# A second v block that accumulates in its own PSUM banks, and layer norm sums that move to bank 1

## The chip, the core and the metric

The kernel runs on one core of a Trainium2 chip. The metric is the device time of one execution in microseconds; lower is better. In what follows PE is the matmul engine (TensorE), DVE the vector engine, ACT the scalar engine, SP the engine that issues most of the loads. PSUM is the memory that PE writes: eight banks of 512 float32 values in each of 128 partitions.

## What is computed

One layer of a hybrid diffusion backbone on 128 context tokens and 256 latent tokens with 1024 features. Only the part around the change matters here:

```python
h  = rms_norm(x, norm1_g) * (1 + mod[:, 1]) + mod[:, 0]
u  = h @ w_in                                  # q, k, v (512 columns each), fourier, conv, gates
q, k, v, uf, uc, ug = split(u, cuts)
oa = attention(q, k, v) @ w_attn_o             # neighbourhood attention for latent tokens
of = fourier_mix(uf, w_fnet)
z  = a * sigmoid(gt)                           # a, gt = the halves of uc
z  = depthwise_conv(z, conv_dw, width 31) + conv_b
oc = silu(layer_norm(z, conv_ln_g, conv_ln_b)) @ w_conv_o
merged = g0 * oa + g1 * of + g2 * oc
x  = x + mod[:, 2] * (merged @ w_out)
# then rms_norm, a hierarchical mixture of experts, the final norm
```

The v columns and the layer norm of the convolution are both computed in the same stretch of the program.

## The kernel before

Each engine has its own program, written out by hand; engines meet by semaphores only. The order of the middle part is one list, WINDOW, that PE, ACT and DVE each walk from front to end, taking from each entry what is theirs. An engine that waits holds everything behind it in its own program.

A projection is cut into chunks of 512 or 1024 weight values per partition. Weights arrive by DMA in a ring of six slots (`raw`), and ACT makes the rounded high part of a chunk (`w_hi`, L526), DVE the rest (`w_lo`, L536, semaphore `lo_ready`). PE multiplies high by high, low by high and high by low: three matmuls at lines L1565, L1566 and L1567 for each piece. The v columns come in two blocks of 256, and each block in two chunks that hold the two halves of the 1024 features. So this text says v0a and v0b for the first block, v1a and v1b for the second. A v chunk is 36 matmuls into three banks (one for each 128 tokens) at 256 columns each, `token_chunk`; the b chunk adds to what the a chunk left there. When a b chunk is done (`chunk_done`), DVE copies the three banks to `v_tok` (L1198) and raises `v_ready`.

Between the chunks of WINDOW stand pieces of other work. On PE these are the `mod` slots (L1603, 16 recorded matmuls each, numbered 19 to 23 here), transposes, and the two sums of the layer norm: `ln` 1 multiplies the convolution's result `acc` by a matrix of ones (L1711; semaphore `ln_mean`), and `ln` 3 does so with its squares `csq` (L1716; `ln_var`). The first has to wait for `conv_step`, that is, for all 62 taps of the convolution, which DVE computes seven at a time between its other work (L1150). After the first sum DVE takes the mean off (L1162), ACT squares (L759), and after the second sum ACT takes the root (L762).

In this stretch PE's program reads: v0a, mod 19, a transpose of the context keys, v0b, a turn of mod rows, mod 20, v1a, mod 21, ln 1, v1b, mod 22, ln 3, mod 23, then the first attention scores (`score` 0, L1666), a turn, and the first gate chunk `g1` 0.
DVE's program in the same stretch reads: split of chunk v1b, copy of the keys, 7 taps, copy of v0, a split, the last 6 taps, another split, the centring of `ln` 2, copy of v1, a split.

Both v blocks are accumulated in banks 0 to 2, so v1a waits until v0 has been copied; the layer norm sums go to bank 5, in which the turned cached keys stood before (`ck_ready` says that ACT has copied them to `ckT`). The scores of the attention go to banks 3 and 4, the transposed probabilities to 5 and 6.

Of the kernel before, what the change touches and what calls it, by code (L numbers as in the profile page):

```python
# [23 lines left out]
ACT = mybir.ActivationFunctionType  # L24
# [15 lines left out]
CW, CK = 256, 31  # L40
PAD = CK // 2
ZW = PAD + NCTX + PAD + NLAT + PAD
CO = ZW - 2 * PAD
# [76 lines left out]
    return s + 1 + (RING_M if s < AGAIN else 0)  # L120

TAPS_PER_CHUNK = 7

UNITS = 3 * PAIRS

# [66 lines left out]
def build(nc, x_prompt, x_sample, cache_k, cache_v, small_rows, w_mod, w_in, rpb, w_attn_o, w_fnet, conv_dw,  # L192
# [3 lines left out]
    with ctx:  # L196
# [27 lines left out]
        ones = R.tile("ones", [P, P])  # L224
# [14 lines left out]
        eps_t = R.tile("eps_t", [P, 1])  # L239
# [26 lines left out]
        v_tok = Rx.tile("v_tok", [P, NT, HEADS * HD])  # L266
        ckT = Rx.tile("ckT", [P, PAIRS, P])
        cv_tok = Rx.tile("cv_tok", [P, HEADS, HD])
        bias = Rx.tile("bias", [P, HEADS, NDR, GRID_W])
# [22 lines left out]
        acc = Rc.tile("acc", [P, 2, CO])  # L292
        csq = Rc.tile("csq", [P, 2, CO])
        crs = Rc.tile("crs", [P, CO])
# [66 lines left out]
        ps = ctx.enter_context(nc.psum_tensor("ps", [P, 8, 512], F32))  # L361
# [309 lines left out]
        def _(act):  # L671
# [83 lines left out]
            def ln_act(stage):  # L755

                if stage == 2:
                    act.wait_ge(ln_centred, 1)
                    act.activation(csq[:], acc[:], ACT.Square).then_inc(ln_sq, 1)  # L759
                elif stage == 3:  # L760
                    act.wait_ge(ln_var, 1)
                    act.activation(crs[:], ps[:, 5, 0:CO], ACT.Sqrt, bias=eps_t[:, 0:1], scale=1.0 / CW).then_inc(ln_std, 1)  # L762
                elif stage == 6:
                    act.wait_ge(ln_out, 1)
                    act.activation(csq[:], acc[:], ACT.Tanh, scale=0.5).then_inc(ln_tanh, 1)
                elif stage == 7:
                    act.wait_ge(silu_ready, 1)
                    for at, o in ((0, 0), (LAT0, NCTX)):
                        w = NCTX if o == 0 else NLAT
                        act.activation(cv_hi[:, :, o:o + w], acc[:, :, at:at + w], ACT.Copy, scale=0.5)\  # L770
                            .then_inc(cv_hi_ready, 1)
# [17 lines left out]
            for what, n in WINDOW:  # L789
                if what == "chunk":  # L790
                    kind, j, part = CHUNKS[n]
# [228 lines left out]
        def _(dve):  # L1020
# [134 lines left out]
            def ln_dve(stage):  # L1155

                if stage == 0:
                    conv_taps(2 * CK)
                elif stage == 2:
                    dve.wait_ge(ln_mean, 1)  # L1160
                    for a in range(2):
                        ins = dve.scalar_tensor_tensor(out=acc[:, a, :], in0=ps[:, 5, 0:CO], scalar=-1.0 / CW,  # L1162
                                                       in1=acc[:, a, :], op0=ALU.mult, op1=ALU.add)
                    ins.then_inc(ln_centred, 1)
                elif stage == 4:
                    dve.wait_ge(ln_std, 1)
                    link(dve.reciprocal(crs[:], crs[:]))
                elif stage == 5:
                    dve.wait_ge(ln_centred, 1)
                    dve.wait_ge(ln_sq, 1)  # L1170
                    for a in range(2):
                        link(dve.tensor_tensor(acc[:, a, :], acc[:, a, :], crs[:], ALU.mult))
                    for a in range(2):
                        ins = dve.tensor_scalar(acc[:, a, :], acc[:, a, :], vec_t[:, V_LG + a:V_LG + a + 1],
                                                vec_t[:, V_LB + a:V_LB + a + 1], ALU.mult, ALU.add)
                        if a == 0:
                            link(ins)
                        else:
                            ins.then_inc(ln_out, 1)
                elif stage == 6:  # L1180
                    dve.wait_ge(ln_out, 1)
                    dve.wait_ge(ln_tanh, 1)
                    dve.scalar_tensor_tensor(out=acc[:], in0=csq[:], scalar=1.0, in1=acc[:], op0=ALU.add, op1=ALU.mult)\
                        .then_inc(silu_ready, 1)
                elif stage == 8:
                    for i, (at, o) in enumerate(((0, 0), (LAT0, NCTX))):
                        w = NCTX if o == 0 else NLAT
                        dve.wait_ge(cv_hi_ready, i + 1)
                        dve.scalar_tensor_tensor(out=cv_lo[:, :, o:o + w], in0=acc[:, :, at:at + w], scalar=0.5,
                                                 in1=cv_hi[:, :, o:o + w].bitcast(F32), op0=ALU.mult, op1=ALU.subtract)\  # L1190
                            .then_inc(cv_ready, 1)

            for what, n in WINDOW:
                if what == "chunk":
                    kind, j, part = CHUNKS[n]
                    if kind == "v" and part == 1:
                        dve.wait_ge(chunk_done, n + 1)
                        dve.tensor_copy(v_tok[:, :, 256 * j:256 * j + 256], ps[:, 0:3, 0:256]).then_inc(v_ready, 1)  # L1198
                    split_to(n + 4)
                elif what == "taps":  # L1200
                    if conv_n == 0:
# [360 lines left out]
        def _(pe):  # L1562
# [142 lines left out]
            def ln_pe(stage):  # L1705

                if stage == 1:
                    pe.wait_ge(ck_ready, 1)
                    pe.wait_ge(conv_step, 2 * CK)
                    for a in range(2):  # L1710
                        ins = pe.matmul(ps[:, 5, 0:CO], ones[:], acc[:, a, :], start=a == 0, stop=a == 1)  # L1711
                    ins.then_inc(ln_mean, 1)
                elif stage == 3:
                    pe.wait_ge(ln_sq, 1)
                    for a in range(2):
                        ins = pe.matmul(ps[:, 5, 0:CO], ones[:], csq[:, a, :], start=a == 0, stop=a == 1)  # L1716
                    ins.then_inc(ln_var, 1)

            def short_chunk(i, bank, x_hi, x_lo, k0, kn):
# [7 lines left out]
            for what, n in WINDOW:  # L1727
                if what == "chunk":
                    kind, j, part = CHUNKS[n]
                    wait_lo(pe, n)  # L1730
                    if kind == "v":
                        if part == 0:
                            pe.wait_ge(k_ready, 4) if j == 0 else pe.wait_ge(v_ready, j)
                            pe.wait_ge(fn_ready, 2)
                        token_chunk(n).then_inc(chunk_done, 1)
                    elif kind == "uc":
                        if j == 0 and part == 1:
                            pe.wait_ge(u_ready, 1)
                        column_chunk(n, 3 + 2 * j + part, h_hi, h_lo).then_inc(chunk_done, 1)
                    else:  # L1740
                        if kind == "q":
                            pe.wait_ge(z_ready, 2) if j == 0 else pe.wait_ge(k_ready, part + 1)
                        else:
                            pe.wait_ge(q_ready, 2 * j + part + 1)
                        column_chunk(n, part, h_hi, h_lo).then_inc(chunk_done, 1)
# [30 lines left out]
                elif what == "ffeat":  # L1776

                    pe.wait_ge(z_ready, n + 1)
                    if n == 1:
                        pe.wait_ge(fn_ready, 1)  # L1780
                    for a in range(2):
                        ins = pe.matmul(ps[:, 2, 0:N], feat_w[:, a, :], z_cs[:, a, :], start=a == 0, stop=a == 1)
                    ins.then_inc(fnet_feat, 1)
                elif what == "score":
                    if n == 0:
                        pe.wait_ge(z_conv, 2)
                    score_unit(n)
                    if n == 0:
                        mod_turn(N_VEC - 1)
                elif what == "pv":  # L1790
                    pv_pair(n)
                elif what == "turn":
                    if n == 0:
                        pe.wait_ge(ln_std, 1)
                        pe.wait_ge(kout_ready, 1)
                    turn_unit(n)
                elif what == "fc":
                    i = chunk_at("fc", n // 4, n % 4)
                    wait_lo(pe, i)
                    if n == 0:  # L1800
                        pe.wait_ge(cv_ready, 2)
                    else:
                        pe.wait_ge(mg2_done, n)
                    short_chunk(i, 2, fn_hi, fn_lo, 0, 2)
                    short_chunk(i, 1, cv_hi, cv_lo, 2, 2).then_inc(chunk_done, 1)
                elif what in ("g1", "g2"):
                    i = chunk_at("g12", n, what == "g2")
                    wait_lo(pe, i)
                    g = 2 * n + (what == "g2")
                    if g >= 2:  # L1810
                        pe.wait_ge(gate_tanh, g)
                    elif g == 1:
                        pe.wait_ge(scale_ready, 2)
                    else:
                        pe.wait_ge(v_ready, 2)
                    column_chunk(i, 7 if g == 1 else 0, h_hi, h_lo).then_inc(chunk_done, 1)
# [409 lines left out]
```

## Time and profile before

| what | value |
|---|---|
| median of 3 runs | 648.44 us |
| lowest and highest of them | 647.53 and 648.80 us |
| the profiled execution's own time | 648.18 us |
| its span, from the first to the last instruction | 646.4 us |
| PE busy in the span | 607.9 us, 94% |
| DVE busy in the span | 320.1 us, 50% |
| mean granted clock of PE | 0.977 of full speed |

The 1.8 us between the time and the span lie outside of the instructions. All durations that follow are from that one execution. The granted clock is given as a share of 2.4 GHz: 1.00 is full speed, 0.50 is 1.2 GHz.

### The profile page before, as it was taken

Reading aid. Unit: us, or ns where it says so; the run is one execution under the profiler, and the core shown is the slowest. Engines: PE = TensorE matmul, PEld = TensorE weight load, DVE = VectorE, ACT = ScalarE, POOL = GpSimd, SP = SyncE. Lnnn points to the kernel's source line nnn. Section 1 sums busy time; section 2 is a strip of 40 time slices with the busy share of each in tenths; the row PEclk is TensorE's granted clock in tenths of the full one; section 3 lists DMA queues with packets and bytes.
Section 4 is the critical chain, followed back from the end, with each engine's and each line's share of the span. In section 5 each row is a group of like instructions: output and inputs, shape, how many; then the busy total and the mean of one; then the engine's idle time right before and its main releaser. Section 6 shows DMA issues by size and latency. Waiting matters only on the chain.

```text
span 646.4 us, 9206 instructions
## 1 busy us (share of the span) xinstructions
PE 607.9 (94%) x3498; PEld 428.3 (66%) x3498; DVE 320.1 (50%) x669; ACT 211.3 (33%) x408; POOL 22.9 (4%) x37
## 2 busy tenths in 40 slices
PE   2879999979999999999999999999999999999983
PEld 1577888868999999899988763444344444454342
DVE  1272369966867657264663734233433252233126
ACT  4282333115655445244431420222122212221122
POOL 1000024000000000000021100000000000000000
PEclk9979999979999999999999889999999999999988
DMA  8996888968009206445047929699999999999702
GB/s 331 387 345 232 286 317 285 310 194 232 2 1 269 67 2 186 141 131 195 1 131 268 382 69 363 255 330 410 421 410 379 407 420 411 391 392 417 284 3 97
DMA packets 84958, 164.09 MB, mean 254 GB/s; under 512 B 10404, under 2 KB 50744, under 8 KB 84920
## 3 DMA queue, kind: packets, MB, share of 16 engines
q1 hardware_dynamic: 82632, 162.49, 69.1%
q10 hardware_dynamic: 2288, 1.08, 0.6%
q8 instruction: 25, 0.41, 0.3%
q14 instruction: 13, 0.11, 0.1%
HBM read 161.46 MB, written 2.10 MB: 253 GB/s over the span
## 4 chain that ended last, share of the span: by engine, by line
PE 90%; DVE 4%; DMA 2%; ACT 2%; issue 2%; SPq 0%; ACTq 0%; DVEq 0%
PE ps L2037 18%; PE ps L1565 14%; PE ps L1567 13%; PE ps L1566 13%; PE ps L2062 9%; PE ps L1603 3%; PE ps L2019 1%; PE ps L2009 1%; PE ps L2010 1%; DMA raw<-w_mod 1%; DMA x_tok<-x_sample 1%; PE ps L1969 1%; PE ps L1912 1%; PE ps L2020 1%; PE ps L1683 1%
## 5 line engine op out<-in xcount | busy, mean ns | idle before, releaser
L1565 PE MATMUL ps<-h_hi,w_hi 128*128 128x384 f32 x288 | 100.7, 350 | 0.3 <-DVE w_lo L536 0.3
L1567 PE MATMUL ps<-h_hi,w_lo 128*128 128x384 f32 x288 | 97.4, 338 | 0.0
L1566 PE MATMUL ps<-h_lo,w_hi 128*128 128x384 f32 x288 | 97.2, 337 | 0.0
L536 DVE TENSOR_TENSOR w_lo<-raw,w_hi 128x1024 fp32r<-128x1024 f32 (+1 forms) x66 | 72.6, 1112 | 23.9 <-ACT w_hi L526 23.3
L2037 PE MATMUL ps<-raw,xp 128*64 128x512 f32 x320 | 73.9, 599 | 0.0
L526 ACT ACTIVATE w_hi<-raw 128x1024 fp32r<-128x1024 f32 (+1 forms) x66 | 61.6, 948 | 22.2 <-DMA raw<-w_in 19.8
L1565 PEld LDWEIGHTS ps<-h_hi,w_hi 128*128 128x128 f32 x288 | 54.1, 188 | 6.6 <-issue 4.9
L1566 PEld LDWEIGHTS ps<-h_lo,w_hi 128*128 128x128 f32 x288 | 54.1, 188 | 0.6 <-issue 0.5
L1567 PEld LDWEIGHTS ps<-h_hi,w_lo 128*128 128x128 f32 x288 | 54.1, 188 | 0.0
L2037 PEld LDWEIGHTS ps<-raw,xp 128*64 128x64 f32 x320 | 20.9, 136 | 37.8 <-issue 37.7
L1455 DVE SCALAR_TENSOR_TENSOR xT<-ps,modT,xT 128x128 f32<-128x128 f32 x80 | 28.0, 412 | 22.0 <-PE ps L2020 21.9
L1150 DVE SCALAR_TENSOR_TENSOR acc<-zpad,taps,acc 128x399 f32<-128x399 f32 x60 | 37.9, 704 | 0.0
L1476 DVE SCALAR_TENSOR_TENSOR s_e<-th_e,ps 128x256 f32<-128x256 f32 x16 | 6.7, 418 | 62.4 <-ACT th_e L944 62.4
L1490 DVE TENSOR_TENSOR y_lo<-ps,y_hi 128x1024 fp32r<-128x1024 f32 x15 | 18.4, 1225 | 36.2 <-ACT y_hi L961 36.2
L2062 PE MATMUL ps<-raw_m,hdT 128*64 128x512 f32 x128 | 30.9, 628 | 0.0
L1565 PE MATMUL ps<-w_hi,h_hi 128*128 128x256 f32 x72 | 23.1, 321 | 8.0 <-DVE w_lo L536 4.7
L2037 PE MATMUL ps<-raw_o,xp 128*64 128x512 f32 x64 | 29.2, 598 | 0.0
L961 ACT ACTIVATE y_hi<-ps 128x1024 fp32r<-128x1024 f32 x15 | 15.3, 1023 | 42.2 <-PE ps L2062 42.2
L1603 PE MATMUL ps<-raw,condp 128*32 128x256 f32 x384 | 26.4, 395 | 1.6 <-DMA raw<-w_mod 1.5
L944 ACT ACTIVATE th_e<-ps 128x256 f32<-128x256 f32 x16 | 6.1, 383 | 56.8 <-PE ps L2037 56.8
L1566 PE MATMUL ps<-w_lo,h_hi 128*128 128x256 f32 x72 | 22.2, 308 | 0.0
L1565 PE MATMUL ps<-mg_hi,w_hi 128*128 128x384 f32 x64 | 22.1, 345 | 0.0
(360 smaller groups left out, 1090.0 us busy)
## 6 DMA issues: line engine op xcount, KB each, us to landing
raw<-w SPq DMA_DIRECT2D x80, 512.0 KB, 7.5
raw<-w_mod SPq DMA_DIRECT2D x24, 1024.0 KB, 7.2
raw_m<-w SPq DMA_DIRECT2D x16, 1024.0 KB, 9.1
raw<-w_in SPq DMA_DIRECT2D x28, 512.0 KB, 6.8
raw_o<-w SPq DMA_DIRECT2D x16, 512.0 KB, 11.2
raw<-w SPq DMA_DIRECT2D x8, 1024.0 KB, 15.3
raw<-w_in SPq DMA_DIRECT2D x7, 1024.0 KB, 9.1
raw<-w_out SPq DMA_DIRECT2D x4, 1024.0 KB, 6.4
```

Of the source, the lines that this page charges most:

```text
L526: act.activation(cut_chunk(w_hi, kind, i % SPLIT), raw_chunk(kind, s % RING, part), ACT.Copy).then_inc(hi_ready, 1)
L536: eng.tensor_tensor(cut_chunk(w_lo, kind, i % SPLIT), raw_chunk(kind, s % RING, part), cut_chunk(w_hi, kind, i % SPLIT).bitcast(F32), ALU. ...
L961: act.activation(y_hi[:], ps[:, 2:4, :].rearrange("p a n -> p (a n)"), ACT.Copy).then_inc(y_hi_ready, 1)
L1150: ins = dve.scalar_tensor_tensor(out=acc[:, a, :], in0=zpad[:, a, t:t + CO], scalar=taps[:, a, t:t + 1], in1=acc[:, a, :], op0=ALU.mult, o ...
L1455: dve.scalar_tensor_tensor(out=xT[:, k, a:b], in0=ps[:, bank, a:b], scalar=modT[:, 40 + k, which:which + 1], in1=xT[:, k, a:b], op0=ALU.mu ...
L1490: dve.tensor_tensor(y_lo[:], ps[:, 2:4, :].rearrange("p a n -> p (a n)"), y_hi[:].bitcast(F32), ALU.subtract).then_inc(y_ready, 1)
L1565: pe.matmul(out, a_hi, b_hi, start=start, stop=False)
L1566: pe.matmul(out, a_hi, b_lo, start=False, stop=False)
L1567: return pe.matmul(out, a_lo, b_hi, start=False, stop=stop)
L1603: ins = pe.matmul(out[32 * q:32 * q + 32], condp[:, 2 * i + k, :], raw[:, s % RING, D * k + 256 * q:D * k + 256 * q + 256], start=i == 0 a ...
L2037: ins = pe.matmul(ps[rows, p % 2, :].rearrange("p (w c) -> p w c", w=2), xp[:, k, x], moe_slot(BUF[s + e2]).rearrange("p (w k c) -> p k w ...
L2062: ins = pe.matmul(ps[rows, 2 + half, :], hdT[:, a, rows], moe_slot(BUF[s + e2])[:, w], start=a == 0, stop=a == 1)
```

## The change

The second v block accumulates in banks 3 to 5, so it no longer waits for the copy of the first. It waits instead for the earlier users of banks 3 to 6, `ck_ready` and `z_conv`. The layer norm sums move from bank 5 to bank 1, so `ln` 1 waits for the copy of v0 (`v_ready` 1) where it waited for `ck_ready`. The first scores, which write banks 3 and 4, wait for the copy of v1 (`v_ready` 2) where they waited for `z_conv`.

```diff
+LN_BANK = 1
@@ ScalarE, ln 3
-  act.activation(crs[:], ps[:, 5, 0:CO], ACT.Sqrt, ...)
+  act.activation(crs[:], ps[:, LN_BANK, 0:CO], ACT.Sqrt, ...)
@@ VectorE, ln 2
-  ins = dve.scalar_tensor_tensor(out=acc[:, a, :], in0=ps[:, 5, 0:CO], ...
+  ins = dve.scalar_tensor_tensor(out=acc[:, a, :], in0=ps[:, LN_BANK, 0:CO], ...
@@ VectorE, chunk
   if kind == "v" and part == 1:
       dve.wait_ge(chunk_done, n + 1)
-      dve.tensor_copy(v_tok[:, :, 256 * j:256 * j + 256], ps[:, 0:3, 0:256]).then_inc(v_ready, 1)
+      dve.tensor_copy(v_tok[:, :, 256 * j:256 * j + 256], ps[:, 3 * j:3 * j + 3, 0:256]).then_inc(v_ready, 1)
@@ TensorE, ln 1 (ln 3: the bank alone)
   if stage == 1:
-      pe.wait_ge(ck_ready, 1)
+      pe.wait_ge(v_ready, 1)
       pe.wait_ge(conv_step, 2 * CK)
       for a in range(2):
-          ins = pe.matmul(ps[:, 5, 0:CO], ones[:], acc[:, a, :], start=a == 0, stop=a == 1)
+          ins = pe.matmul(ps[:, LN_BANK, 0:CO], ones[:], acc[:, a, :], start=a == 0, stop=a == 1)
@@ TensorE, chunk
   if kind == "v":
       if part == 0:
-          pe.wait_ge(k_ready, 4) if j == 0 else pe.wait_ge(v_ready, j)
-          pe.wait_ge(fn_ready, 2)
-      token_chunk(n).then_inc(chunk_done, 1)
+          pe.wait_ge(k_ready, 4) if j == 0 else pe.wait_ge(ck_ready, 1)
+          pe.wait_ge(fn_ready, 2) if j == 0 else pe.wait_ge(z_conv, 2)
+      token_chunk(n, 3 * j).then_inc(chunk_done, 1)
@@ TensorE, score
   if n == 0:
-      pe.wait_ge(z_conv, 2)
+      pe.wait_ge(v_ready, 2)
   score_unit(n)
```

No instruction moves on any engine; only what three of PE's instructions wait for is another. All lines behind the new constant stand one further down, so L1711 before is L1712 after. On PE, from mod 21 over the first sum of the layer norm to the start of v1b, the program before reads:

```order
L1603 MATMUL ps<-raw,condp 32x256 [waits raw_ready0]
L1603 MATMUL ps<-raw,condp 32x256 x7
L1711 MATMUL ps<-acc,ones 128x399 [waits conv_step,ck_ready]
L1711 MATMUL ps<-acc,ones 128x399
L1565 MATMUL ps<-w_hi,h_hi 128x256 [waits lo_ready]
```

and after:

```order
L1604 MATMUL ps<-raw,condp 32x256 [waits raw_ready0]
L1604 MATMUL ps<-raw,condp 32x256 x7
L1712 MATMUL ps<-acc,ones 128x399 [waits conv_step,v_ready]
L1712 MATMUL ps<-acc,ones 128x399
L1566 MATMUL ps<-w_hi,h_hi 128x256 [waits lo_ready]
```

The wait for the convolution (`conv_step`) stays where it was.

## Rows read from the trace of the kernel before

**Rows 1.** The page, part 4: shares of the chain that ended last, by engine.

```profile
PE 90%; DVE 4%; DMA 2%; ACT 2%; issue 2%; SPq 0%; ACTq 0%; DVEq 0%
```

**Rows 2.** Stretches: length, busy time by engine, granted clock, DMA share, GB/s.

```profile
130.57:133.83 3.26, 0.00 (x0) 0.03 (x1) 3.26 (x7) 2.00 (x2) 0.00 (x0) 0.80 0.84 250
133.83:139.30 5.47, 5.47 (x25) 5.47 (x26) 5.44 (x8) 0.00 (x0) 0.00 (x0) 0.50 0.91 263
139.30:151.10 11.80, 11.80 (x104) 8.35 (x103) 2.85 (x5) 3.27 (x4) 0.00 (x0) 1.00 0.43 118
...
170.00:190.00 20.00, 20.00 (x127) 18.38 (x126) 12.00 (x35) 9.25 (x25) 0.00 (x0) 1.00 0.00 1
```

**Rows 3.** PE in order of time, 112 to 172 us (start, duration, what).

```profile
118.82 0.39 PE L1565 MATMUL ps<-w_hi,h_hi 128*128 128x256 f32 x1
...
123.28 1.07 PE L1603 MATMUL ps<-raw,condp 128*32 128x256 f32 x16
...
129.50 1.07 PE L1603 MATMUL ps<-raw,condp 128*32 128x256 f32 x16
133.83 0.55 PE L1565 MATMUL ps<-w_hi,h_hi 128*128 128x256 f32 x1 [3.26 <-issue]
...
140.73 1.07 PE L1603 MATMUL ps<-raw,condp 128*32 128x256 f32 x16
141.73 1.61 PE L1711 MATMUL ps<-acc,ones 128*128 128x399 f32 x4
142.87 0.59 PE L1565 MATMUL ps<-w_hi,h_hi 128*128 128x256 f32 x1
...
147.58 1.07 PE L1603 MATMUL ps<-raw,condp 128*32 128x256 f32 x16
148.58 1.61 PE L1716 MATMUL ps<-csq,ones 128*128 128x399 f32 x4
...
151.12 0.49 PE L1666 MATMUL ps<-kT,qT 64*128 64x128 f32 x4
```

**Rows 4.** DVE in order of time, the same stretch.

```profile
127.22 1.22 DVE L536 TENSOR_TENSOR w_lo<-raw,w_hi 128x1024 fp32r<-128x1024 f32 x1
...
132.77 0.96 DVE L1198 COPY v_tok<-ps 128x768 f32<-128x768 f32 x1
...
134.77 3.37 DVE L1150 SCALAR_TENSOR_TENSOR acc<-zpad,taps,acc 128x399 f32<-128x399 f32 x6
138.04 1.23 DVE L536 TENSOR_TENSOR w_lo<-raw,w_hi 128x1024 fp32r<-128x1024 f32 x1
143.38 1.05 DVE L1162 SCALAR_TENSOR_TENSOR acc<-ps,acc 128x399 f32<-128x399 f32 x2 [4.11 <-PE ps L1711]
147.69 0.96 DVE L1198 COPY v_tok<-ps 128x768 f32<-128x768 f32 x1 [3.26 <-PE ps L1567]
```

**Rows 5.** The one copy to ckT (duration in ns, start in us).

```profile
L808 ACT ACTIVATE ckT<-ps x1: 598/598/598, 86.2 to 86.2; 128x512 f32<-128x512 f32 x1
```

**Rows 6.** SP's issues in order of time, the same stretch.

```profile
113.52 6.31 SPq L579 DMA_DIRECT2D raw<-w_mod  x3
```

**Rows 7.** PE in order of time, around its wait at 269 us.

```profile
270.32 0.41 PE L1565 MATMUL ps<-at_hi,w_hi 128*128 128x384 f32 x1 [1.22 <-issue]
```

**Rows 8.** Stretches around these two waits, columns as in group 2.

```profile
270.30:274.50 4.20, 4.18 (x24) 4.16 (x24) 1.70 (x3) 0.55 (x2) 0.00 (x0) 1.00 0.01 4
...
620.60:624.00 3.40, 3.40 (x10) 0.97 (x8) 0.00 (x0) 0.44 (x1) 0.00 (x0) 0.51 0.02 5
```

**Rows 9.** PE in order of time, around its waits at 617 us.

```profile
613.07 3.60 PE L2062 MATMUL ps<-raw,hdT 128*64 128x512 f32 x16
...
619.06 0.50 PE L2009 MATMUL ps<-y_hi,sel_eT 128*128 128x512 f32 x1 [2.01 <-DVE y_lo L1490]
...
620.19 5.35 PE L2062 MATMUL ps<-raw_m,hdT 128*64 128x512 f32 x16
```

**Rows 10.** ACT in order of time, the same stretch.

```profile
144.47 0.87 ACT L759 ACTIVATE csq<-acc 128x798 f32<-128x798 f32 x1 [11.85 <-DVE acc L1162]
```

More of the change, by code:

```diff
@@ L761, in ln_act @@
                     act.wait_ge(ln_var, 1)
-                    act.activation(crs[:], ps[:, 5, 0:CO], ACT.Sqrt, bias=eps_t[:, 0:1], scale=1.0 / CW).then_inc(ln_std, 1)
+                    act.activation(crs[:], ps[:, LN_BANK, 0:CO], ACT.Sqrt, bias=eps_t[:, 0:1], scale=1.0 / CW).then_inc(ln_std, 1)
                 elif stage == 6:
@@ L1161, in ln_dve @@
                     for a in range(2):
-                        ins = dve.scalar_tensor_tensor(out=acc[:, a, :], in0=ps[:, 5, 0:CO], scalar=-1.0 / CW,
+                        ins = dve.scalar_tensor_tensor(out=acc[:, a, :], in0=ps[:, LN_BANK, 0:CO], scalar=-1.0 / CW,
                                                        in1=acc[:, a, :], op0=ALU.mult, op1=ALU.add)
@@ L1715, in ln_pe @@
                     for a in range(2):
-                        ins = pe.matmul(ps[:, 5, 0:CO], ones[:], csq[:, a, :], start=a == 0, stop=a == 1)
+                        ins = pe.matmul(ps[:, LN_BANK, 0:CO], ones[:], csq[:, a, :], start=a == 0, stop=a == 1)
                     ins.then_inc(ln_var, 1)
```

## The prediction

> **What bounds the kernel now.** I read the page first, then the stretches with their granted clock, then PE and DVE in order of time where PE stops, and last the other places where PE stops. PE makes up 90% of the chain that ended last [rows 1]: what PE loses it loses for the kernel, unless it would have waited later anyway. From 139.30 us on the stretches show PE busy for their whole length: 11.80 of 11.80 us, and 20.00 of 20.00 us from 170 on, where the DMA engines even stand still (share 0.00) because the ring is full [rows 2]. So there is no later wait that would swallow a few microseconds won at 130 us, and no stream of loads that sets the pace there: slots of the ring come free as PE and DVE use them up, so an earlier PE also issues the next loads earlier.
>
> The stretch of the change is where PE does stop. It ends mod 20 at 129.50 + 1.07 = 130.57 us and starts v1a at 133.83 us, 3.26 us later [rows 3]. The row calls this "issue", but DVE's copy of v0 ends at 132.77 + 0.96 = 133.73 us [rows 4], 0.10 us ahead of v1a, and v1a waits for `v_ready`: it is the copy that releases it. The copy was not late because v0b was late. It stood in DVE's program behind the taps, and DVE never rests before it.
>
> The stop has a second price. PE's granted clock is 0.80 in the mean of the idle stretch and 0.50, that is 1.2 GHz, in the 5.47 us behind it; after 139.30 us it is 1.00 again [rows 2]. v0a takes from 118.82 to 123.28, 4.46 us, at full clock. v1a, the same 36 matmuls, takes from 133.83 to 140.73, 6.90 us [rows 3]. So the low clock cost 2.44 us, and stop and low clock together 5.70 us.
>
> **The change, part by part.**
>
> *v1a no longer waits for the copy.* Its new waits are long satisfied: the cached keys were copied to `ckT` at 86.2 us [rows 5]; `z_conv` precedes every tap, and DVE is in the last taps here [rows 4]. Its weights are ready too: the split for v1b, the later of the two chunks, ends at 127.22 + 1.22 = 128.44 us [rows 4]. The instruction behind a mod slot starts 1.00 us after it (140.73 to 141.73), so v1a can start at 129.50 + 1.00 = 130.50 us, with PE working without a break, hence at full clock: 4.46 us. mod 21 then starts at 134.96 us. Its load is the first of three issued from 113.52 us on [rows 6], so it is no hindrance. ln 1 is PE's next at 135.96 us, where before it came at 141.73 us.
>
> *ln 1 now finds the convolution unfinished.* This is where the stall goes. DVE's last six taps end at 134.77 + 3.37 = 138.14 us [rows 4]. DVE is busy from one instruction to the next up to there and waits for nothing that the change makes earlier: the copy of v0, the split and the taps stay in their order. With the same 0.10 us from DVE's end to PE's start, ln 1 starts at 138.24 us. Its other new wait, `v_ready` 1, was met at 133.73 us. ln 1 is thus 141.73 − 138.24 = 3.49 us earlier. The same by parts: 3.26 us of old idle and 2.44 us of low clock go, and PE now idles from 134.96 + 1.07 = 136.03 to 138.24, 2.21 us; 5.70 − 2.21 = 3.49. Behind ln 1 in PE's program stand v1b, mod 22, ln 3, mod 23 and the scores, and DVE's centring waits for it, so all of them wait out these 2.21 us.
>
> *The low clock after the new idle.* No trace shows this wait, so I bound it by its nearest likes. A wait of 1.22 us at 269 us was followed by a clock of 1.00 [rows 7, 8]: cost nothing. A wait of 2.01 us that ended at 619.06 us was followed, 1.5 us later, by 3.40 us at a clock of 0.51; the sixteen matmuls of L2062 that fell into it took 5.35 us, against 3.60 us for sixteen of the same shape just before the wait [rows 8, 9]: cost 1.75 us. The 3.26 us here cost 2.44. The new wait of 2.21 us is nearest to the one of 2.01, so I take 1.75 us and keep 0 and 2.44 as ends. It would fall on v1b. A gain below 0 has no like here.
>
> The Trainium skill ("TensorE: Matmul & The Clock Gate", section "HAM oscillation — how this bites in real kernels") states as its abstract rule that PE must not be left idle for longer than a bound that lies above the new wait. By that rule the new wait would cost no clock, and the sum would be the full 3.49 us. The trace does not bear it out: the wait of 2.01 us, shorter still, was followed by half the clock [rows 8, 9].
>
> *Behind ln 1.* v1b follows ln 1 by 1.14 us (141.73 to 142.87) and takes 4.71 us (to 147.58) as before. ln 3 waits for the squares. The centring starts 1.65 us after ln 1 (141.73 to 143.38), by when DVE's next split, ended at 138.04 + 1.23 = 139.27 us, is over; the square starts 1.09 us later and lasts 0.87 us [rows 4, 10]. That gives 138.24 + 1.65 + 1.09 + 0.87 = 141.85 us, and PE is at ln 3 no earlier than 138.24 + 6.85 = 145.09 us: 3.2 us of cover, then the wait would come out of the gain.
>
> *The scores now wait for the copy of v1.* Behind them stand the turn of mod rows and all gate chunks. The copy needs DVE free (140.94 us, after the centring) and v1b done. It ended at 147.69 + 0.96 = 148.65 us, and the scores started at 151.12 us [rows 3, 4]: mod 22, ln 3 and mod 23 give it 2.47 us of cover, and all of these move together. So this wait costs nothing; a copy more than 2.47 us late would hold PE for the rest.
>
> *Banks and counts.* PE, DVE and ACT execute the same instructions with the same number of waits on other banks. The work that hid the centring and the root is the same work, moved with ln 1. I put this at 0.
>
> **Sum.** 3.49 − 1.75 = 1.74 us. From the profiled execution's own 648.18 us that gives 646.4 us; its time is 0.26 us under the median of the runs, 648.44 us, so against the median I write 646.7 us, with an own range of 646.1 to 647.1 us.
>
> **The rivals.**
>
> *The clock holds (chance 0.2).* With the wait cut from 3.26 to 2.21 us and v1a ahead of it at full speed, the clock may not fall, as after the 1.22 us. Then the gain is 3.49 us: 644.95 us. Against it stands the wait of 2.01 us. The Trainium skill's rule above would have it so.
>
> *The gain melts to within 0.2% (chance 0.25).* 0.2% is 1.30 us, about what a measurement of this kernel can tell from no change. Two ways lead here with one mechanism, the length of the low stretch. If the new low stretch costs as much as the old, 2.44 us, the gain is 1.05 us. And the 5.47 us of low clock in v1a belong to one execution; where the old low stretch lasts 3.40 us, as the one at 620 us, it costs 2.44 × 3.40 / 5.47 = 1.52 us, 0.92 us less, and the gain is 1.74 − 0.92 = 0.82 us: 647.6 us. The runs of before differ by 1.27 us among themselves, so something like it does happen.
>
> *Slower (chance 0.05).* PE falls to the low clock at the new wait and stays there through v1b, mod 22, ln 3 and the gate chunks. At 1.75 us lost in 3.40 us, the 3.49 us are used up after 6.8 us of low clock, and 0.2% more is lost after 9.3 us: 649.8 us. For it speaks that the 3.3 us from 134.96 to 138.24 now hold a mod slot and a wait alone; against it, that from ln 1 on PE's work has no gap and the longest low stretch on these rows is the 5.47 us and a part of the idle ahead.
>
> *The change does not take hold,* because v1a meets another wait at once: nothing in the rows is late there, and I give it no share.
>
> **How the numbers follow.** The likeliest has 0.5, and lies wholly beyond 0.2%; with the holding clock that makes faster 0.7, within 0.2% 0.25, slower 0.05. The range reaches from just under the holding clock, 644.8 us, to 647.9 us above the melted gain; it leaves out the slower case and the edges.
>
> **What would show it.** In the profile after: v1a starts at about 130.5 us with no idle ahead and takes 4.5 us; a new idle of about 2.2 us stands before ln 1 and ends 0.1 us after the last taps; ln 1 starts near 138.2 us; a low clock of some 3.4 us then lies on v1b, which takes some 6 instead of 4.7 us; the scores follow mod 23 without a wait. The prediction fails if the clock does not fall (more gain), if ln 1 starts later than 138.3 us (DVE's taps were slowed), or if the scores wait for the copy.

## The result

| | before | after |
|---|---|---|
| median of the first comparison (4 runs each) | 648.4 us | 643.3 us |
| lowest to highest | 647.53 to 648.80 us | 641.86 to 644.10 us |
| profiled execution: time, span, mean granted clock | 648.18 us, 646.4 us, 0.977 | 643.32 us, 641.5 us, 0.984 |

The ratio of the times is 0.9921, with a 95% interval of 0.9900 to 0.9941: 5.1 us faster. I had written 646.7 us with a range of 644.8 to 647.9 us, so the gain is nearly three times what I took, and the time lies below the range.

PE in order of time after the change (start, duration, what, idle ahead). Lines of code stand one further down than before:

```profile
129.47 1.07 PE L1604 MATMUL ps<-raw,condp 128*32 128x256 f32 x16
...
134.95 1.07 PE L1604 MATMUL ps<-raw,condp 128*32 128x256 f32 x16
...
138.26 1.58 PE L1712 MATMUL ps<-acc,ones 128*128 128x399 f32 x4 [2.24 <-DVE acc L1151]
...
144.04 1.07 PE L1604 MATMUL ps<-raw,condp 128*32 128x256 f32 x16
145.04 1.61 PE L1717 MATMUL ps<-csq,ones 128*128 128x399 f32 x4
146.58 1.07 PE L1604 MATMUL ps<-raw,condp 128*32 128x256 f32 x16
147.58 0.49 PE L1667 MATMUL ps<-kT,qT 64*128 64x128 f32 x4
```

These answer to [rows 3]. The wait ahead of v1a is gone, mod 21 starts at 134.95 us instead of 140.73, and a new wait of 2.24 us stands ahead of ln 1. It ends at 138.26 us, and its releaser is DVE's line of taps. The scores start at 147.58 instead of 151.12 us and follow mod 23 at once.

DVE in the same stretch, against [rows 4]:

```profile
132.75 0.95 DVE L1199 COPY v_tok<-ps 128x768 f32<-128x768 f32 x1
133.62 1.22 DVE L537 TENSOR_TENSOR w_lo<-raw,w_hi 128x1024 fp32r<-128x1024 f32 x1
134.75 3.36 DVE L1151 SCALAR_TENSOR_TENSOR acc<-zpad,taps,acc 128x399 f32<-128x399 f32 x6
138.03 1.22 DVE L537 TENSOR_TENSOR w_lo<-raw,w_hi 128x1024 fp32r<-128x1024 f32 x1
139.88 1.05 DVE L1163 SCALAR_TENSOR_TENSOR acc<-ps,acc 128x399 f32<-128x399 f32 x2 [0.63 <-PE ps L1712]
144.15 0.96 DVE L1199 COPY v_tok<-ps 128x768 f32<-128x768 f32 x1 [3.22 <-PE ps L1568]
```

Up to 138 us DVE does the same as before within 0.02 us: it was not sped up, it is only no longer in front of v1a. The last taps end at 134.75 + 3.36 = 138.11 us, 0.15 us ahead of ln 1.

The stretches of v1a, of the new wait, of ln 1 and of v1b after the change, columns as in [rows 2]:

```profile
130.55:134.95 4.40, 4.40 (x37) 4.26 (x37) 4.40 (x8) 2.01 (x2) 0.00 (x0) 1.00 0.90 280
136.02:138.26 2.24, 0.00 (x1) 0.03 (x1) 2.24 (x5) 0.00 (x0) 0.00 (x0) 1.00 1.19 301
138.26:139.40 1.14, 1.14 (x5) 0.70 (x5) 0.99 (x1) 0.00 (x0) 0.00 (x0) 1.00 1.20 290
139.40:144.04 4.64, 4.64 (x38) 4.36 (x36) 1.05 (x2) 2.67 (x3) 0.00 (x0) 1.00 0.63 153
```

The granted clock is 1.00 all through. v1a needs 4.4 us, and v1b, on which I had put 1.75 us of low clock, needs its 4.64 us. From mod 20 to the scores the kernel before took 151.12 − 129.50 = 21.62 us, the changed one takes 147.58 − 129.47 = 18.11 us: 3.51 us, against the 3.49 us worked out before any low clock was taken off.

That leaves 4.90 − 3.51 = 1.39 us of the two spans' difference. It lies at a place that the change does not touch, behind the wait of [rows 9]. PE after the change, there:

```profile
609.68 3.60 PE L2063 MATMUL ps<-raw,hdT 128*64 128x512 f32 x16
...
615.67 0.50 PE L2010 MATMUL ps<-y_hi,sel_eT 128*128 128x512 f32 x1 [2.01 <-DVE y_lo L1491]
...
616.79 3.65 PE L2063 MATMUL ps<-raw_m,hdT 128*64 128x512 f32 x16
```

The wait is the same 2.01 us, but the sixteen matmuls behind it take 3.65 us, where they took 5.35 us at half the clock. From the scores to the end of the span it was 646.4 − 151.12 = 495.28 us, and is 641.5 − 147.58 = 493.92 us: 1.36 us less. The sixteen matmuls alone give 1.70 us; small differences before and behind them take 0.3 us of it back.

### The profile page after: what moved, and what is told of

Read it like the earlier page. It is cut to its first block, busy times and chain, and to the rows that moved or that the text cites. A ratio compares the mean times of both kernels' runs of the same rounds, so it can differ in the third digit from the quotient of the medians.

```text
span 641.5 us, 9206 instructions
## 1 busy us (share of the span) xinstructions
PE 604.0 (94%) x3498; PEld 425.7 (66%) x3498; DVE 319.6 (50%) x669; ACT 211.3 (33%) x408; POOL 22.6 (4%) x37
## 4 chain that ended last, share of the span: by engine, by line
PE 82%; DVE 10%; DMA 4%; ACT 2%; issue 1%; SPq 0%; ACTq 0%; DVEq 0%
PE ps L2038 18%; PE ps L1566 11%; PE ps L1568 11%; PE ps L1567 11%; PE ps L2063 9%; DVE acc L1151 5%; DVE w_lo L537 2%; PE ps L1604 2%; PE ps L2020 1%; DMA raw<-w_in 1%; PE ps L2010 1%; PE ps L2011 1%; DMA raw<-w_mod 1%; DMA x_tok<-x_sample 1%; PE ps L1970 1%
## 5 line engine op out<-in xcount | busy, mean ns | idle before, releaser
L2063 PE MATMUL ps<-raw_m,hdT 128*64 128x512 f32 x128 | 29.2, 599 | 0.0
L1568 PE MATMUL ps<-mg_hi,w_lo 128*128 128x384 f32 x64 | 21.6, 338 | 0.0
```

The source lines that it names most:

```text
L1568: return pe.matmul(out, a_lo, b_hi, start=False, stop=stop)
L2063: ins = pe.matmul(ps[rows, 2 + half, :], hdT[:, a, rows], moe_slot(BUF[s + e2])[:, w], start=a == 0, stop=a == 1)
```

## Experiments

My theory after the result (A): the change gives 3.5 us in the v stretch, by one shorter wait and by the clock, which fell to half behind the old wait and holds behind the new one; the rest is a low stretch elsewhere that one execution has and another has not. The rivals: the banks themselves matter; the low clock is no cost; the low stretch at 617 us is gone for good; the low clock behind the new wait comes often, and the first profile was lucky.

### What the stop ahead of v1a cost

```diff
 if kind == "v":
+    if part == 0 and j == 1:
+        for _ in range(26):
+            pe.matmul(ps[:, 3, 0:256], h_hi[:, 0, 0:P], h_hi[:, 0, 0:256], start=True, stop=True)
     if part == 0:
```

> The kernel before with 26 extra matmuls of 256 columns into bank 3, which nobody reads, in PE's wait ahead of v1a: the wait stays, but PE is not idle in it. Theory A (the stop cost twice: 3.26 us of wait and 2.44 us of low clock behind it): v1a runs at full clock, 4.5 instead of 6.9 us, but ln 1 then waits for the taps until 138.24 us only if v1a starts before 132.8; it starts at 133.8, so ln 1 comes at 139.3 instead of 141.7: 648.4 - 2.4 = 646.0 us. Rival B (the clock does not matter here, only the copy's lateness): 648.4 us.

Measured: 645.65 us against 648.02 us, ratio 0.9958 (0.9934 to 0.9982): 2.4 us gained by matmuls whose result is thrown away. PE in order of time and the two stretches of the extra matmuls and of v1a, in this kernel:

```profile
131.45 3.37 PE L1734 MATMUL ps<-h_hi 128*128 128x256 f32 x26
135.01 0.39 PE L1565 MATMUL ps<-w_hi,h_hi 128*128 128x256 f32 x1 [0.19 <-DVE v_tok L1198]
```

```profile
131.45:134.80 3.35, 3.35 (x30) 3.17 (x26) 3.35 (x6) 2.01 (x2) 0.00 (x0) 1.00 0.95 248
134.80:139.47 4.67, 4.48 (x37) 4.33 (x37) 4.67 (x9) 0.00 (x0) 0.00 (x0) 1.00 1.08 316
```

v1a still waits for DVE's copy, and this time the row names it; but the clock holds, and v1a runs in 4.5 instead of 6.9 us. From mod 20 to the scores this profile takes 19.37 us, 2.25 us less than [rows 3]. So the low clock cost about the 2.4 us read from [rows 2, 3] (the interval of the ratio allows 1.2 to 4.3 us), and rival B falls.

### Whether the banks matter

```diff
@@ TensorE, ln 1
-pe.wait_ge(ck_ready, 1)
+pe.wait_ge(kout_ready, 1)
 pe.wait_ge(conv_step, 2 * CK)
 ...
-ins = pe.matmul(ps[:, 5, 0:CO], ones[:], acc[:, a, :], ...)     # likewise the three others
+ins = pe.matmul(ps[:, 6, 0:CO], ones[:], acc[:, a, :], ...)
```

> The kernel before with the layer norm sums in bank 6 instead of 5 (their wait is for the copy of the context keys), both v blocks still in banks 0 to 2: a bank is moved and no wait of weight. Theory A (only what v1a waits for matters): 648.4 us, within 0.2%. Rival C (the banks themselves matter, for the sums or for who reads them beside PE): up to the 5.1 us that the change gave, 643.3 us.

Measured: 648.02 us against 648.02 us, ratio 1.0001 (0.9979 to 1.0023). v1a's first row in this kernel:

```profile
134.39 0.55 PE L1565 MATMUL ps<-w_hi,h_hi 128*128 128x256 f32 x1 [3.30 <-issue]
```

The wait is there as before. Another bank for the sums by itself is worth nothing that these runs can tell; rival C falls as far as the sums go. Other banks for the v block without its other waits were not tried.

### Filling the new wait with work

```diff
-        WINDOW += [("ln", 1), ("ln", 2)]
+        WINDOW += [("mod", 22), ("mod", 23), ("ln", 1), ("ln", 2)]
```

(and both are taken out where they stood.)

> The changed kernel with mod 22 and mod 23 moved ahead of ln 1, so that PE's 2.24 us wait for the taps is filled with 2.0 us of work that it has to do anyway. Theory A (the wait ahead of ln 1 is now the only loss here, and nothing later swallows the gain): the wait shrinks to 0.2 us, the scores come 2.0 us earlier, 641.3 us. Rival E (the chain over the copy of v1 or the layer norm is next): the scores wait for the copy, or the first fc chunk for the convolution's result; then less than 1 us is gained, 642.5 us or more.

Measured: 640.12 us (4 runs, 639.84 to 640.52), ratio to before 0.9874 (0.9858 to 0.9890), the best of all kernels here. PE in this kernel:

```profile
135.45 2.80 PE L1604 MATMUL ps<-raw,condp 128*32 128x256 f32 x48
138.82 1.58 PE L1712 MATMUL ps<-acc,ones 128*128 128x399 f32 x4 [0.58 <-DVE acc L1151]
```

The three mod slots stand together, and the wait ahead of ln 1 is 0.58 us. From mod 20 to the scores it takes 15.98 us, 2.13 less than the changed kernel. Some of that comes back: a wait of 0.97 us for DVE's modulation work appears ahead of the second gate chunk, as rival E had it in part. That the time is nevertheless 1.2 us under my 641.3 goes with another low stretch that is not there: this profile has no low clock between 365 and 382 us, where that of the changed kernel has two low stretches of 3.42 us; its scores to the end take 492.54 us. Whether the edit does this or the execution is not shown: the next two kernels each show one of the two, and one profile with the old order (before_w617, below) shows neither.

Then, with the mod slots where the edit above put them, the modulation work (modend) was moved ahead of the layer norm's scaling on DVE (the lines are those of the changed kernel):

```diff
-WINDOW += [("mod", 23), ("ln", 5), ("modend", 0), ("ln", 6)]
+WINDOW += [("modend", 0), ("ln", 5), ("ln", 6)]
```

> The changed kernel with mod 22 and mod 23 ahead of ln 1 as in after_fill, and DVE's last work on the modulation (modend) moved ahead of the layer norm's scaling (ln 5). In after_fill PE waited 1.0 us for that DVE work ahead of the second gate chunk. Theory: this wait goes, 1.0 us is gained on after_fill: 639.1 us. Rival: the layer norm, now 0.6 us later on DVE, holds the first fc chunk instead, and nothing is gained: 640.1 us.

Measured: 641.95 us (639.41 to 644.23), ratio 0.9901 (0.9874 to 0.9928). The wait ahead of the second gate chunk is gone from the profile, and one of 0.2 us for DVE's probabilities stands in its place, but the time did not follow: the forecast missed. PE at the wait for DVE near the end, in this kernel:

```profile
613.65 0.50 PE L2010 MATMUL ps<-y_hi,sel_eT 128*128 128x512 f32 x1 [2.01 <-DVE y_lo L1491]
...
614.78 5.35 PE L2063 MATMUL ps<-raw_m,hdT 128*64 128x512 f32 x16
```

Here the low stretch of the kernel before is back, 5.35 us for the sixteen matmuls. So it is not gone for good by the change of banks. With eight extra matmuls in that wait:

```diff
 hid_turn(3)
+if last:
+    dense(8)
 if not last:
```

> The kernel of fill2 with the eight extra matmuls in the wait for DVE at about 612 us. If the clock falls there in some executions, up to 1.75 us are gained on fill2; if it seldom does, as in the changed kernel, the two are equal within 0.2%.

Measured: 641.58 us (639.43 to 642.39), ratio 0.9894 (0.9870 to 0.9918): not to be told from fill2, whose runs spread over 4.8 us. Which of these three kernels is best is not settled by these few runs; the lowest median is that of the first.

### How long the wait may be

```diff
-    WINDOW += [_c, ("mod", 11 + _i)]
+    WINDOW += [_c, ("mod", 11 + _i)] if _i != 10 else [_c]
@@
-        WINDOW += [("ln", 1), ("ln", 2)]
+        WINDOW += [("ln", 1), ("mod", 21), ("ln", 2)]
```

> The changed kernel with mod 21 moved behind ln 1: v1a is followed by the wait for the taps at once, 3.3 us as long as the wait that the change removed, where the changed kernel waits 2.24 us. Theory F (the length of the wait decides whether the clock falls): the clock falls as it did ahead of v1a, v1b takes 6 to 7 us instead of 4.7, and with mod 21 no longer hidden (1.0 us) the time is 643.0 + 1.0 + 1.75 to 2.4 = 645.8 to 646.4 us. Rival G (what surrounds the wait decides: dense matmuls ahead of it and behind it hold the clock): 643.0 + 1.0 = 644.0 us, v1b at 4.7 us.

Measured: 647.74 us over 10 runs, ratio to before 0.9995 (0.9976 to 1.0015): nearly the whole gain is lost by one mod slot that stands behind the wait instead of ahead of it. PE and the stretches from the wait on, in this kernel:

```profile
138.70 2.41 PE L1712 MATMUL ps<-acc,ones 128*128 128x399 f32 x4 [3.51 <-DVE acc L1151]
141.04 1.87 PE L1604 MATMUL ps<-raw,condp 128*32 128x256 f32 x16
```

```profile
135.19:138.70 3.51, 0.00 (x0) 0.03 (x1) 3.51 (x8) 0.00 (x0) 0.00 (x0) 1.00 1.05 287
138.70:139.31 0.61, 0.61 (x2) 0.46 (x3) 0.61 (x1) 0.00 (x0) 0.00 (x0) 1.00 0.05 13
139.31:142.72 3.41, 3.41 (x19) 0.94 (x17) 1.43 (x3) 0.48 (x1) 0.00 (x0) 0.50 0.00 0
```

The clock falls 0.61 us after work resumed. ln 1 then takes 2.41 instead of 1.58 us and the mod slot 1.87 instead of 1.07. From mod 20 to the scores it is 21.21 us, 3.10 more than in the changed kernel: 1.0 for the slot that no longer fills the wait and 2.1 for the clock. Theory F holds here and rival G falls: v1a's dense matmuls ahead of a wait of 3.5 us do not hold the clock. That length alone decides is not shown; the profiles below speak against it for waits between 2 and 2.5 us. The low stretch near the end is back too (620.59 to 624.00 us), which F did not say; it is the rest of the 4.7 us by which this profile is longer than the changed kernel's.

### Whether the clock falls at the new wait

```diff
 pe.wait_ge(v_ready, 1)
+for _ in range(18):
+    pe.matmul(ps[:, 0, 0:256], h_hi[:, 0, 0:P], h_hi[:, 0, 0:256], start=True, stop=True)
 pe.wait_ge(conv_step, 2 * CK)
```

> The changed kernel with 18 extra matmuls of 256 columns into bank 0, which nobody reads, in the 2.24 us wait ahead of ln 1 (2.1 us of them). Theory A as it now stands (the clock did not fall at the new wait in either profile): no change, 643.0 us within 0.2%. Rival (it falls there in a share of the executions, and my term of 1.75 us was right for those): 0.5 us or more are gained.

Measured: 644.00 us (4 runs, 642.13 to 644.81), ratio to before 0.9920 (0.9899 to 0.9942), that of the changed kernel being 0.9921: nothing gained. PE is busy in all but 0.2 us of the wait, and the stretch takes 18.49 us. So in the usual execution the new wait costs its length and no clock.

The changed kernel itself was run again, first in 5 runs and then in single ones for the profile; likewise the kernel before.

> The changed kernel once more, unchanged. Theory A: 3.5 us of the 5.1 come from the v stretch in every execution, and the other 1.6 from low clock stretches that an execution has or has not (at the new wait ahead of ln 1, at the wait around 616 us). Then the times spread by 1.5 us or more, the granted clock of a run tells them apart, and a low stretch of 3.4 us that falls on dense matmuls costs 1.75 us. Rival D: the missing low stretch at 616 us is a fixed result of the change; then the profile shows none there again.

> The changed kernel a third time, for its profile. Theory A: clock at full speed behind the 2.3 us wait ahead of ln 1, v1b at 4.7 us, as in the two profiles so far; the low stretch at 614 us may be there or not.

> The kernel before once more, for its profile. Theory A: the low clock behind the 3.3 us wait ahead of v1a is there again and v1a takes 6 to 7 us; the low stretch at 617 us is there in some executions and not in others (before had it, bank_alone, with the same waits, had not).

> The changed kernel, one more profile. From mod 20 to the first scores it takes 18.1 to 18.5 us where the clock holds behind the new wait and 19.7 us where it falls; from the scores to the end 493.9 us without a low stretch at 614 us and 495.4 us with it. If the four numbers so far are typical, the clock holds at both places.

> The same once more: 18.1 to 18.5 or 19.7 us, 493.9 or 495.4 us.

> The same once more: 18.1 to 18.5 or 19.7 us, 493.9 or 495.4 us.

> The kernel before, one more profile. From mod 20 to the first scores 21.6 to 21.9 us with a low stretch of 6.8 us that begins in the wait, or 20.9 us with one of 3.4 us; from the scores to the end 493.9 or 495.4 us, the latter where the low stretch at 617 us is there.

Measured: after_again 642.91 us (641.72 to 643.97), ratio 0.9910 (0.9896 to 0.9925). Against the 648.02 us of the kernel before, in 22 runs, that is 5.1 us once more, so the part beyond the 3.5 us is not an accident of the first two profiles alone. What each profiled execution shows (from the starts of rows and the spans, in us):

| profile | its time | mod 20 starts | mod 20 to the scores | scores to the end | clock low behind the wait | clock low at 614 to 625 us |
|---|---|---|---|---|---|---|
| before | 648.18 | 129.50 | 21.62 | 495.28 | yes | yes |
| before_again | 647.24 | 129.70 | 21.86 | 493.94 | yes | no |
| before_third | 648.68 | 129.84 | 21.68 | 495.38 | yes | yes |
| after | 643.32 | 129.47 | 18.11 | 493.92 | no | no |
| after_again | 643.97 | 130.04 | 18.22 | 493.94 | no | no |
| after_third | 646.54 | 130.35 | 19.68 | 494.77 | yes | no |
| after_fourth | 644.42 | 130.42 | 18.34 | 493.84 | no | no |
| after_fifth | 644.29 | 130.29 | 18.27 | 493.94 | no | no |
| after_sixth | 644.20 | 130.33 | 18.07 | 494.00 | no | no |

The third profile of the changed kernel is the execution that I had forecast. PE and the stretches from the new wait on, there:

```profile
139.19 1.64 PE L1712 MATMUL ps<-acc,ones 128*128 128x399 f32 x4 [2.29 <-DVE acc L1151]
```

```profile
136.90:139.19 2.29, 0.00 (x1) 0.03 (x1) 2.29 (x5) 0.00 (x0) 0.00 (x0) 1.00 1.17 310
139.19:140.58 1.39, 1.39 (x5) 0.84 (x5) 0.98 (x1) 0.00 (x0) 0.00 (x0) 1.00 1.19 289
140.58:144.00 3.42, 3.42 (x17) 3.38 (x16) 1.05 (x2) 2.03 (x3) 0.00 (x0) 0.50 0.81 199
```

After a wait of 2.29 us the clock falls 1.39 us into the work, for 3.42 us, on v1b, and the stretch takes 1.57 us longer than in the first profile (19.68 against 18.11): the 1.75 us of the forecast, about. But that is one profile of six. In the five others the new wait lasted 2.20 to 2.48 us and the clock held, so the one that brought it down was not the longest. The longest, in after_fourth:

```profile
139.44 1.58 PE L1712 MATMUL ps<-acc,ones 128*128 128x399 f32 x4 [2.48 <-DVE acc L1151]
```

### The wait at 617 us

The same eight extra matmuls as above, in the kernel before and in the changed one:

> The kernel before with eight extra matmuls of 512 columns into bank 0, which nobody reads, in the 2.01 us wait for DVE at 617 us. The change does not touch that place, but its profile had no low clock there and that of before had 3.4 us of it, worth 1.75 us. Theory H (in the kernel before the low stretch at 617 us is usual): 1.0 to 1.75 us are gained, 646.3 to 647.0 us. Rival (it was an accident of one profile): 648.0 us.

> The changed kernel with the same eight matmuls in the wait at 614 us. Theory H (the changed kernel has the low stretch there seldom, since neither of its two profiles shows it): 643.0 us within 0.2%. Rival (it has it as often as the kernel before, and the remainder of the gain came from elsewhere): 1.0 to 1.75 us are gained, 641.3 to 642.0 us.

Measured: the kernel before with them 644.85 us (5 runs, 643.55 to 648.29) against 648.19 us, ratio 0.9957 (0.9928 to 0.9986); the changed kernel with them 645.63 us (4 runs, 644.52 to 646.03), ratio to before 0.9957 (0.9941 to 0.9974). The first gains, and more than the 1.0 to 1.75 us that the wait is worth; but its profile also lacks the two low stretches between 368 and 382 us, with 491.63 us from the scores to the end, so the size tells nothing about the wait alone. It shows something else, at the old wait ahead of v1a, which this edit does not touch. PE there, and the low stretch and v1a:

```profile
135.36 0.55 PE L1565 MATMUL ps<-w_hi,h_hi 128*128 128x256 f32 x1 [3.72 <-issue]
```

```profile
134.95:138.37 3.42, 3.01 (x14) 3.04 (x15) 3.42 (x6) 0.00 (x0) 0.00 (x0) 0.51 1.10 342
135.36:141.12 5.76, 5.76 (x36) 5.62 (x37) 5.45 (x8) 0.00 (x0) 0.00 (x0) 0.74 0.80 228
```

The wait is longer than in [rows 3], 3.72 us, yet the low stretch lasts 3.42 us where that of [rows 2, 3] lasted 6.83 us (132.47 to 139.30), and v1a takes 5.76 instead of 6.90 us; from mod 20 to the scores it is 20.90 us. So the price of the old stop, too, differs from one execution to the next.

The second gains nothing, as theory H wants, but is 2.3 us over the changed kernel in the median, against both expectations. Its profile shows 18.27 and 493.89 us, like the changed kernel's, and differs by a mod 20 that starts at 130.64 instead of 129.47 us. Another low stretch has part in that: between 32 and 43 us the clock is low for 10.24 us in this profile and for 6.83 us in the changed kernel's first. In all 18 profiles mod 20 starts at 130.29 to 131.06 us where it was 10.24 us, seven of them, and at 129.47 to 130.35 us where it was 6.83 us. What the other three executions lost is not seen. The pair is inconclusive.

That the low stretch there comes and goes by execution is seen in the table, and in before_again's rows, with the same program as before:

```profile
619.58 0.50 PE L2009 MATMUL ps<-y_hi,sel_eT 128*128 128x512 f32 x1 [2.01 <-DVE y_lo L1490]
...
620.71 3.65 PE L2062 MATMUL ps<-raw_m,hdT 128*64 128x512 f32 x16
```

The wait is the same 2.01 us as in [rows 9], and the matmuls behind it take 3.65 instead of 5.35 us.

## Why the prediction missed

**v1a starts without a wait: right.** It was to start at 130.50 us and take 4.46 us; mod 21 behind it came at 134.95 us, for 134.96 forecast.

**The stall goes to ln 1, which waits for the taps: right.** 138.24 us forecast, 138.26 us measured; 2.21 us of wait forecast, 2.24 us measured (2.20 to 2.48 us in the six profiles). The part of the sum that can be read off the rows, 3.49 us, measured 3.51.

**"The low clock after the new idle": wrong, and the step that decided.** I bounded its cost between 0 and 2.44 us and took 1.75, since the wait of 2.01 us in [rows 9] was nearest in length to the new one. It measured 0 in five of six profiles of the changed kernel and 1.57 us in one, and extra matmuls in the wait gained nothing. It makes 1.75 of the 3.4 us between my 646.7 us and the median of 643.3 us. Two things were wrong with my choice. I took a row of one execution for a rule: before_again and bank_alone have the same wait of 2.01 us, and behind it full clock. And I gave the case that the clock holds 0.2, where the profiles came out five to one. The abstract rule in the Trainium skill ("TensorE: Matmul & The Clock Gate", section "HAM oscillation — how this bites in real kernels"), which I set aside, gave the better forecast for this wait: 2.20 to 2.48 us of idle time, within its bound, left the clock up in five of six profiles. As an absolute bound the traces do not bear it out: the 3.26 to 3.34 us ahead of v1a in the three profiles of the kernel before, after_third's 2.29 us and the 2.01 us of [rows 9] lie within it too, and were followed by half the clock.

**The remainder, 1.4 us: put at nothing, and wrong.** I let everything behind the scores move unchanged. The low clock at 617 us accounts for the whole of what was measured there, 493.92 against 495.28 us. It was a fault to treat that row only as a likeness for another wait: it is itself a cost of 1.4 to 1.75 us that an execution has or has not, and a range for the time must hold it. The kernel before shows it in two of three profiles; of its variants before_warm shows it and bank_alone does not. The changed kernel shows it in none of six; of its variants after_long and fill2 show it, after_warm and after_fill do not. Whether the change makes it rarer, by the times at which PE gets there, or whether six were lucky, stays open.

**The rivals.** "The clock holds" was the right one, and with 644.95 us still too high by the remainder. "The gain melts" rested on the low stretch ahead of v1a being shorter in other executions; in the three profiles of before it began in the wait each time, and the stretch took 21.62 to 21.86 us. In before_w617 it was that short, 3.42 us, and the stretch took 20.90 us, 0.72 less than in [rows 3], where I had put 0.92. That alone melts no gain, since the 1.75 us behind the new wait were mostly not spent. "Slower" was seen nowhere: on v1b no low stretch was longer than 3.42 us. The scores' new wait for the copy cost nothing, as forecast: the copy ended at 144.15 + 0.96 = 145.11 us, the scores started at 147.58.

## What to carry to other kernels

A wait on PE has two prices, its length and the clock behind it. The length can be worked out from rows by asking which engine's work is late next (2.21 us forecast here, 2.20 to 2.48 us in six profiles); whether the clock falls behind a wait of this length is a matter of executions, and its price should enter a forecast as two cases with a chance each, not as a row's duration. The same goes for low stretches far from the change: the forecast for a whole kernel has to hold them as a spread. When a wait can't be removed, put work that PE has to do anyway ahead of it: two mod slots there were worth 2.1 us of this stretch, and one mod slot taken away from there cost 3.1 us, 1.0 for the slot and 2.1 for the clock.

## What the runs showed of the hardware

- The same program's time goes with its granted clock from run to run. Of 50 later runs of the kernel before, six at a mean granted clock of 0.984 to 0.987 took 643.18 to 645.12 us, and all at 0.977 or less took 647.55 to 649.90 us. So the fastest runs of the kernel before are as fast as usual runs of the changed one, and a single run of each decides nothing.
- Waits of 3.26 to 3.72 us ahead of v1a or ln 1 came with half the clock in all six profiles that have one; those of 2.20 to 2.48 us in one of seven; the wait of 2.01 us near the end in five of fifteen. Where that last one was filled with matmuls, in three profiles, the clock held.
- A longer wait did not make a longer low stretch: 3.42 us at 1.2 GHz behind a wait of 2.29 us, 3.41 us behind one of 3.51 us, 3.42 us behind one of 3.72 us, but 6.83 us, begun within the wait, at one of 3.26 us.
- Matmuls that nobody reads paid: 26 of them in a wait of 3.3 us made the kernel before 2.4 us faster. In a wait behind which the clock held anyway, 18 of them gained nothing.
